# Head groups of the second attention four ticks apart in place of three

### Which function is being tuned?

```python
for blk in range(S // Q_BLOCK):          # two query tiles of 128
    z = jnp.einsum('bqhd,bkhd->bhqk', qb, kb) * scale
    causal = s_pos < t_pos
    lbeta = jax.nn.log_sigmoid(z)
    l1m = jnp.where(causal, lbeta - z, 0.0)
    rc = lax.cumsum(l1m, axis=3, reverse=True)
    A = jnp.where(causal, jnp.exp(lbeta + rc - l1m), 0.0)
    outs.append(jnp.einsum('bhqk,bkhd->bqhd', A, v[:, :end]))
...
uc = jnp.take(u_tab, ic, axis=0)         # PEER: 128 rows for each token
vc = jnp.take(v_tab, ic, axis=0)
act = jax.nn.gelu(jnp.einsum('cd,ckd->ck', xc, uc))
out = jnp.einsum('ck,ckd->cd', gc * act, vc)
```

### Which lines change?

The step from one head group to the next goes from three ticks to four. The steps of a group are given names and new ticks: the scores stay at 0, softplus at 1, masked softplus and running sums at 2; the argument goes from 3 to 4, the exponential from 3 to 5, mask and weighted values from 4 to 6, and the copy from 5 to 7. In the tick of the exponential of one group the softplus of the next also stands. All that follows in the chain, from the output projection to the choice for the next phase, moves five ticks later. The operations and their semaphores are the same.

```diff
--- before.py
+++ after.py
@@ -77,10 +77,11 @@
 SQUARE2, SCALE2, TURN2, GAIN2 = 7, 8, 8, 9
 KEY, VALUE, KEY_COPY, KEY_TURN, KEY_KEEP, VALUE_KEEP = 9, 13, 13, 14, 15, 17
 QUERY, QUERY_COPY, QUERY_TURN, QUERY_KEEP = 17, 21, 21, 22
-HEADS, GROUP, GROUPS = 22, 3, HEADS2 // 4
-MERGE, ADD3, SQUARE3, SCALE3, TURN3, GAIN3 = 34, 38, 38, 39, 39, 40
-ASK, ASK_COPY, SCORE, SCORE_KEEP = (40, 44), (44, 48), (44, 48), (45, 49)
-TOKENS, CHOOSE = 49, 46
+HEADS, GROUP, GROUPS = 22, 4, HEADS2 // 4
+SOFT, MASKED, SUMS, ARGUE, EXPS, CAUSAL, WEIGH, KEEP = 1, 2, 2, 4, 5, 6, 6, 7
+MERGE, ADD3, SQUARE3, SCALE3, TURN3, GAIN3 = 39, 43, 43, 44, 44, 45
+ASK, ASK_COPY, SCORE, SCORE_KEEP = (45, 49), (49, 53), (49, 53), (50, 54)
+TOKENS, CHOOSE = 54, 51
 TAIL_TICKS = 9
 EARLY = 10
 
@@ -900,7 +901,7 @@
                                                  stop=True, skip_group_check=True)
                         last.then_inc(S["z_done"], 1)
 
-                    if t == HEADS + GROUP * g + 2:
+                    if t == HEADS + GROUP * g + SUMS:
                         pe.wait_ge(S["spm_ready"], no + 1)
                         sp_all = sp_buf[:, 0:4 * n * P].rearrange("p (i j t) -> p i j t", i=4, j=n)
                         spm = spm_buf.rearrange("p (i t) -> p i t", i=4)
@@ -916,7 +917,7 @@
                                                  skip_group_check=True)
                         last.then_inc(S["rc_done"], 1)
 
-                    if t == HEADS + GROUP * g + 4:
+                    if t == HEADS + GROUP * g + WEIGH:
                         pe.wait_ge(S["a_ready"], no + 1)
                         for i in range(4):
                             h, lo = 4 * g + i, DH * (i % 2)
@@ -1259,7 +1260,7 @@
 
                 for g in range(GROUPS):
                     bank, no, cols = (A, B)[g % 2], GROUPS * q + g, 4 * n * P
-                    if t == HEADS + GROUP * g + 1:
+                    if t == HEADS + GROUP * g + SOFT:
                         act.wait_ge(S["z_done"], no + 1)
                         if no:
                             act.wait_ge(S["spm_ready"], no)
@@ -1267,10 +1268,10 @@
                         step.link(act.activation(sides(a_buf, cols), pair(bank, cols), ACT.Abs))
                         step.link(act.activation(a, a, ACT.Exp, scale=-1.0))
                         act.activation(a, a, ACT.Ln, bias=1.0).then_inc(S["ln_ready"], 1)
-                    if t == HEADS + GROUP * g + 3:
+                    if t == HEADS + GROUP * g + EXPS:
                         act.wait_ge(S["arg_ready"], no + 1)
                         act.activation(w_buf[:, 0:cols], w_buf[:, 0:cols], ACT.Exp).then_inc(S["w_exp"], 1)
-                    if t == HEADS + GROUP * g + 5:
+                    if t == HEADS + GROUP * g + KEEP:
                         act.wait_ge(S["o_done"], no + 1)
                         act.copy(gatebuf[:, 2 * g * P:2 * (g + 1) * P], ps[:, bank, 0:2 * P]).then_inc(S["o_ready"], 1)
 
@@ -1798,19 +1799,19 @@
                 for g in range(GROUPS):
                     bank, no, cols = (A, B)[g % 2], GROUPS * q + g, 4 * n * P
                     heads = lambda buf: buf[:, 0:cols].rearrange("p (i j t) -> p i j t", i=4, j=n)[:, :, tt, :]
-                    if t == HEADS + GROUP * g + 2:
+                    if t == HEADS + GROUP * g + MASKED:
                         dve.wait_ge(S["ln_ready"], no + 1)
                         link(dve.scalar_tensor_tensor(sides(sp_buf, cols), pair(bank, cols), 0.0, sides(a_buf, cols),
                                                       op0=ALU.max, op1=ALU.add))
                         dve.tensor_tensor(spm_buf.rearrange("p (i t) -> p i t", i=4), heads(sp_buf), mask2, ALU.mult)\
                             .then_inc(S["spm_ready"], 1)
-                    if t == HEADS + GROUP * g + 3:
+                    if t == HEADS + GROUP * g + ARGUE:
                         dve.wait_ge(S["rc_done"], no + 1)
                         if no:
                             dve.wait_ge(S["o_done"], no)
                         dve.tensor_tensor(sides(w_buf, cols), pair(bank, cols), sides(sp_buf, cols), ALU.subtract)\
                             .then_inc(S["arg_ready"], 1)
-                    if t == HEADS + GROUP * g + 4:
+                    if t == HEADS + GROUP * g + CAUSAL:
                         dve.wait_ge(S["w_exp"], no + 1)
                         dve.tensor_tensor(heads(w_buf), heads(w_buf), mask2, ALU.mult).then_inc(S["a_ready"], 1)
```

### What does the profiler show before the change?

How to read it: one execution, slowest core, us unless ns; L and a number is a source line. 1 busy time by engine, 2 the same in 40 slices (tenths; PEclk the granted TensorE clock), 3 DMA queues, 4 the chain that set the end, 5 groups by cost and what they waited for, 6 DMA issues and landing times.

```text
span 2875.3 us, 29405 instructions
## 1 busy us (share of the span) xinstructions
PE 2555.7 (89%) x9916; PEld 1276.8 (44%) x9916; DVE 1343.3 (47%) x3589; ACT 651.8 (23%) x1471; POOL 499.2 (17%) x540
## 2 busy tenths in 40 slices
PE   8899999999999998889777789889789789797776
PEld 6654444443443434778333334446334346333332
DVE  2322222212222112343777776675675675677753
ACT  1310010101000011131222233452232542232212
POOL 1000000000000000001333332232422222333330
PEclk9979999999999999999999999999999899998999
DMA  6559999999999997355999999999999999999994
GB/s 209 222 232 404 419 418 417 419 417 419 418 417 418 417 418 282 109 206 196 421 421 421 421 420 379 410 379 406 421 419 417 377 347 393 421 419 421 422 421 177
DMA packets 180496, 1063.16 MB, mean 370 GB/s; under 512 B 18673, under 2 KB 19089, under 8 KB 81969
## 3 DMA queue, kind: packets, MB, share of 16 engines
q0 software_dynamic: 74880, 540.05, 46.0%
q1 hardware_dynamic: 105520, 521.96, 45.5%
HBM read 1059.31 MB, written 2.62 MB: 369 GB/s over the span
## 4 chain that ended last, share of the span: by engine, by line
PE 53%; DMA 24%; DVE 10%; SPq 6%; ACT 5%; issue 2%; POOL 0%; DVEq 0%; ACTq 0%; POOLq 0%
DMA big<-in_uv,small 16%; PE ps L994 15%; PE ps L658 14%; DMA big<-in_w_gate_up 7%; PE ps L511 7%; PE ps L648 3%; SPq L399 3%; PE ps L811 3%; DVE big L1720 3%; SPq L391 3%; PE ps L945 2%; PE ps L693 2%; PE ps L827 1%; ACT L1316 1%; PE ps L586 1%
## 5 line engine op out<-in xcount | busy, mean ns | idle before, releaser
L994 PE MATMUL ps<-big,small 128*128 128x512 f32 x2048 | 997.1, 637 | 226.6 <-ACT small L1321 226.4
L1861 POOL DMA_INDIRECT big<-in_uv,small x512 | 485.8, 949 | 2265.2 <-DVE small L1700 1279.3
L994 PEld LDWEIGHTS ps<-big,small 128*128 128x128 f32 x2048 | 400.4, 202 | 779.6 <-issue 447.4
L658 PE MATMUL ps<-big 128*64 128x512 f32 x3072 | 705.9, 601 | 22.6 <-DMA big<-in_w_gate_up 18.5
L1720 DVE SCALAR_TENSOR_TENSOR big<-big,ps 128x1024 f32<-128x1024 f32 x512 | 612.6, 1217 | 210.7 <-DMA big<-in_uv,small 209.4
L658 PEld LDWEIGHTS ps<-big 128*64 128x64 f32 x3072 | 203.4, 137 | 418.0 <-issue 340.4
L1321 ACT ACTIVATE small<-con,small 128x128 f32<-128x128 f32 x512 | 177.6, 394 | 309.7 <-DVE small L1731 308.0
L1538 DVE COPY big<-ps 128x512 f32<-128x512 f32 x32 | 22.1, 692 | 418.4 <-PE ps L658 418.4
L511 PE MATMUL ps<-hT,ring 128*128 128x256 f32 x768 | 173.6, 387 | 8.8 <-DVE hT L1361 5.7
L1524 DVE TENSOR_TENSOR big<-ps,big 128x256 f32<-128x256 f32 x64 | 27.2, 424 | 310.8 <-PE ps L675 310.8
L1316 ACT ACTIVATE small<-small 128x2 f32<-128x2 f32 x256 | 52.2, 204 | 527.7 <-DVE big L1720 527.1
(11 more groups left out here) (270 smaller groups left out, 1854.5 us busy)
## 6 DMA issues: line engine op xcount, KB each, us to landing
big<-in_w_gate_up SPq DMA_DIRECT2D x256, 1024.0 KB, 19.7
big<-in_w_down SPq DMA_DIRECT2D x128, 1024.0 KB, 23.4
ring<-in_peer_w_q SPq DMA_DIRECT2D x48, 512.0 KB, 8.1
ring<-in_ple_w_gate SPq DMA_DIRECT2D x32, 512.0 KB, 15.0
ring<-in_w_kv SPq DMA_DIRECT2D x22, 512.0 KB, 10.0
ring<-in_w_in SPq DMA_DIRECT2D x16, 512.0 KB, 5.4
ring<-in_a_w_in SPq DMA_DIRECT2D x16, 512.0 KB, 3.7
big<-in_uv,small POOLq DMA_INDIRECT x512, 15.9
```

Of the source, the lines that this page charges most:

```text
L658: last = pe.matmul(ps[side * CAP:(side + 1) * CAP, bank + b, :], o, w[:, at:at + BANK], start=start, stop=stop, skip_group_check=True)
L994: last = pe.matmul(ps[:, out_bank(f) + z, :], diagonal(k), rows(k)[:, D + z * BANK:D + (z + 1) * BANK], start=(k % PHASE == 0), stop=((k + ...
L1861: pool.indirect_dma_start(out=rows(k), out_offset=None, in_=io[f"uv{n // UNITS}"], in_offset=bass.IndirectOffsetOnAxis(ap=rows_at[:, at:at ...
```

### How long did it take before?

| | before |
|---|---|
| time, median of three (lowest to highest) | 2870.07 us (2867.79 to 2871.93) |
| profiled execution: time, span | 2877.28 us, 2875.3 us |
| TensorE busy | 89% of the span |
| VectorE, ScalarE, GpSimd busy | 47%, 23%, 17% |
| mean rate of the DMA engines | 370 GB/s |
| chain that ended last: TensorE, DMA, VectorE, ScalarE | 53%, 24%, 10%, 5% |

### Did it help?

The kernel needs nearly the same time, 0.2% less.

The kernel after takes 2866.52 us (median of 22 runs, 2861.71 to 2874.81), the kernel before in the same comparison 2873.61 us (22 runs). The ratio is 0.998 with a 95% interval of 0.9972 to 0.9989: faster by 7.1 us or 0.2%, about half of what was forecast.

What follows compares the result with a forecast made beforehand. Head groups should be gather-bound but were held by the tick handover, paced by ScalarE's gelu. Nearly all of 7 us in the first tile and 7 of 20 in the second gave 13 us: 2857 us, 2844 to 2868 in 8 of 10 cases.

Steps and rivals of the forecast that it cites:

- the merged exponential: Head groups, four ticks apart: one group's exponential falls into the next group's softplus tick, saving table loads and a wait.
- the head groups hold back the gathers: Head groups of both query tiles: gathers should bound but fall from 421 GB/s to 379, 377 and 347.
- 27 us of missing transfer: Slices with head groups: 7.2, 7.5 and 12.6 us missing against 421 GB/s, the most the change can win.
- no engine is full there: Head-group stretches, of 20 us: ScalarE 13.6 and 13.4, TensorE 16.8 and 16.6, VectorE 14.8 and 16.7 busy.
- the plain ticks at the end: End of the phase: each group's fourth tick is taken from here and costs nothing at the gathers' pace.
- Two table loads of 1.28 us go for each merged pair: ScalarE in the head groups: two loads saved per merged pair, three pairs in a tile.
- the wait on VectorE goes: Head groups, tick of the weights' exponential, 7.1 us: ScalarE's wait on VectorE before its two table loads disappears.
- The merged tick at 7.7 us: Tick holding one group's exponential and the next group's softplus: estimated at 7.1 + 0.6 = 7.7 us.
- the other three at 4.1 to 4.6: A group's other three ticks: 4.1 to 4.6 us each, so four take 20 to 21.5 against 20 of transfer.
- In the first tile nearly all of 7 us comes back: First query tile's head groups: nearly all of 7 us of missing transfer is won back.
- I take 7 of 20: Second query tile's head groups, with passes twice as wide: 7 of 20 us of missing transfer is won back.

### Why was the prediction right in its direction and wrong in its size?

The forecast was 2857 us, 13 us less than before; the kernel after won 7.1 us. (A tick is the stretch from one gelu of ScalarE to the next, a pair of gathered rows for each token.)

The main cause of the gain is the free tick between TensorE's running sums and VectorE's argument, the subtraction that reads them. Before, VectorE sat idle 14.3 us ahead of its eight arguments until the sums came, and ScalarE 9.3 us behind it; after, VectorE's wait is 0.4 us. With that step alone moved from tick 3 to tick 4, in a version with groups three ticks apart and the same merged exponential, the kernel went from 2893.1 to 2866.9 us, the head groups of the two tiles from 187.9 to 161.3 us, and the wait from 20.3 to 0.4 us. With four ticks between groups and all steps at their old offsets it took 2888.4 us and the wait was 19.8 us; so the spacing as such gives nothing, and three ticks with the room took as long as the kernel after, 2866.9 beside 2866.5 us. In groups four ticks apart the room was not moved by itself.

The forecast was built on another step, the merged exponential, and that step failed: held against groups with the exponential on its own, it saved nothing. With the room kept and the exponential moved out of the next group's softplus tick (mask, weighted values and copy a tick earlier with it) the kernel took 2856.1 us beside 2866.5. Four ticks that end with a merged one were 1.0 to 2.0 us longer than the same ticks with the exponential on its own, 5.0 us over both tiles' head groups. Another 5.8 us of the difference lies in the ticks behind the groups, where no merged tick stands; it may come from the three later steps. So the direction came out right by luck: the forecast gave no price to the wait for the running sums, which is what the change won by.

Point by point:

- That the head groups hold back the gathers, that 27 us of missing transfer is the ceiling, and that no engine is full there: the first is borne out in part. Between the kernel after and the version with the exponential on its own the missing transfer fell by 10.9 us and the time by 10.4 (13.4 between the two profiled executions). The best runs, 2856 us, won 16 us, so the ceiling was not reached and not tested. That no engine is full was so before (TensorE 16.6 to 16.8 of 20 us); after, TensorE was busy 19.8 us of one window in the second tile.
- That the plain ticks at the end cost 5.0 us and are given up for nothing at that pace: nearly so. They took 5.0 us each, 25 in all, and the end of the phases got 23.6 and 22.8 us shorter.
- "Two table loads of 1.28 us go for each merged pair ... and the wait on VectorE goes": this step failed. Eight loads went in all and not the twelve of three pairs in each of two tiles, for before one softplus in each tile already shared its loads. These are 10.2 us of ScalarE, but in the forecast they counted as time of the tick. With one exponential to a tick its two loads lie for the most part beside VectorE's dot products and the tick takes 4.4 us; merged, they make one tick of 7.5 us for ScalarE, in which VectorE idled up to 5.0 us in the first tile, and the ticks around it wait for VectorE instead. ScalarE waited 53.1 us for the dot products in the two head stretches with merged steps, and 40.9 us without.
- The wait that the forecast saw go, 2.91 us of ScalarE ahead of its diagonals, was read wrongly: it ends with the coefficients, which stand on VectorE behind a piece of the choice of picks (the search for the rows to gather), and it is there at 2.91 us after the change as well. The waits that did go, VectorE's 14.3 us for the running sums and ScalarE's 9.3 us for the argument behind them, were not in the sum.
- The merged tick at 7.7 us and the other three at 4.1 to 4.6, 20 to 21.5 us for four: mis-sized. ScalarE's own part of the merged tick is 7.5 us, but with the wait for the coefficients it took 10.2, and a group took 22.6 us and the next 25.1 in the first tile (25.7 and 27.8 in the second), for the pieces of the choice delay the gelu in the plain ticks too. With those pieces put behind the softplus ticks the 17 ticks of the first tile took 82.0 in place of 96.6 us, and the kernel 2856.3 us.
- "In the first tile nearly all of 7 us comes back; in the second ... I take 7 of 20": the first tile is where the sum missed. In the traces its phase won 0.9 us: 2.3 in the head groups, most of it lost again behind them. The phase of the second won 7.4 us, but only 3.6 of them in the head groups and 4.3 in the 14 ticks behind, so that this term came out is luck too.

The Trainium skill, ScalarE: Activation LUTs, section "Table sets: the hidden batching unit", has the rule to batch calls by table set, all the exponentials together. The trace agrees that this saves loads, eight of 1.28 us; the time here went the other way, 2866.5 us batched and 2856.1 us apart (with three later steps a tick earlier), and the measurement decides.

What stays open: why four ticks at the old offsets cost 15.6 us against before was not taken apart; the longer wait for the sums (19.8 beside 14.3 us) and the pieces of the choice that came into the groups are both seen in its trace. Of the 20 us by which merging three ticks apart without the room was slower than before, the longer wait (20.3 beside 14.3 us) is only a part. The version with the exponential on its own moved three later steps by a tick as well and ran at a higher granted clock in the head stretches (0.97 and 0.94 beside 0.90), and the shares of these were not measured. Why the second tile won 4.3 us behind its head groups was not looked into. The two improvements of 10 us each, that one and the moved choice, were not tried together.

### What carries over to other kernels?

In a loop of ticks where several engines run in order, look for the step that follows in the very next tick on an engine that runs ahead of the one it waits for: here VectorE ahead of TensorE, 14 us of idle time in two short stretches, and one tick of room took it away. Count a table load as saved only where the engine has nothing to wait for; loads spread over ticks lay mostly beside VectorE's work, and joined in one tick they made the tick long and the others idle, 1 to 2 us more for a group of heads. Before counting a wait as won, follow it to the instruction that ends it: ScalarE's two waits for VectorE here, 2.91 us for the coefficients and 9.3 us in all for the argument, had different causes, and only the second was touched by the change.

### What did the runs show of the hardware?

The switch between functions costs what the load itself takes. The load at 1883.30 us of the kernel after lasts 1.28 us and the exponential starts at 1884.60 us, 0.02 us behind it; the load at 1886.39 starts 0.02 us after the exponential ahead of it ends. The Trainium skill, ScalarE: Activation LUTs, section "What ACT_TABLE_LOAD costs", states about 1283 ns for the load, with which the trace agrees, and a drain of about 1380 ns beside it, which does not show here; the measurement decides. Between the exponential and the logarithm of the softplus, back to back, a load stands in every group (1886.39 us).
